# Order of the work around two norms, and halo tiles packed by two, in a two-layer encoder trunk

## The chip, the cores and the metric

The kernel is one program on all 8 cores of a Trainium2 chip, without exchange between the cores. Each core works out its own 128 of the 1024 rows. The metric is the device time of the slowest core, in microseconds (us); the median of 3 runs is given. The engines are named as in the profile: PE is TensorE, DVE is VectorE, ACT is ScalarE, POOL is GpSimd and SP is SyncE, which here only issues transfers.

## The reference

Two layers on x (1024 rows of 1024 channels), all in float32. Each of four sub-layers adds to the residual stream: h = h + rms_norm(f(rms_norm(h))). The sub-layers, in order:

1. a gated mixer: z = gelu(hn @ w_in + b_in), 4096 wide, is split into u and v; v is layer-normed and mixed over blocks of 128 rows; (u * mixed) @ w_out;
2. a feed-forward: gate, up = hn @ w_gate_up (2 x 2816 wide); (silu(gate) * up) @ w_down;
3. attention over a window of two chunks of 64 rows, with 16 query heads and 2 heads of keys and values, which come from h through a norm of their own and w_kv; both queries and keys are rotated (RoPE), and the softmax has a learned sink per head;
4. a feed-forward as the second.

```
def swiglu(hn, w_gate_up, w_down):
    gate, up = jnp.split(hn @ w_gate_up, 2, axis=-1)
    return (jax.nn.silu(gate) * up) @ w_down
...
    h = h + rms_norm(mix, norm_mix_post[layer])
    ff = swiglu(rms_norm(h, norm_ffn_pre[layer]), f_w_gate_up[layer], f_w_down[layer])
    h = h + rms_norm(ff, norm_ffn_post[layer])
```

## The kernel before

**Rows of a core.** A core has 128 own rows (tile "o"), and in the first layer also 64 rows ahead of them (tile "h", the halo), since the attention of the second layer looks back at their keys and values. Everything up to the keys is computed for both.

**Arithmetic.** A product in float32 is made of three passes of a faster type (fp32r): weights and rows are split into a high part (rounded by ACT: WH, and XS, HS, XQ or OS for rows) and a low part (the rest, by DVE: WL). `own_pass` (line 592) multiplies high rows by high weights, low rows by high weights and high rows by low weights; `halo_pass` (line 599) has both parts of the halo's rows side by side, and needs two passes. A matmul covers 128 x 512. Keys are computed in plain float32 from XK, without parts (lines 898 and 904).

**Weights** come in 99 units of 1 MB (4 matmuls a pass). SP issues them in order into a ring of buffers `raw`; `hi` on ACT (line 1052) and `lo` on DVE (line 1356) split each, four units ahead of TensorE. `half_lo` (line 1361) is a `lo` in two halves. Two more buffers of the ring lie over tiles that are used earlier: the unit U_MORE may be issued once the halo's part of the second norm is done, the next (the third of the attention's output weights) once the keys are rotated (`sp.wait_ge(k_rot, 4)`). SP issues in program order, so whatever comes later waits for this one as well.

**Order.** Each engine has its own instruction list, written out by hand, and engines wait for each other on semaphores.

- Feed-forward: 11 slabs of 256 hidden columns. A slab takes two units (gate and up columns side by side); then ACT applies silu, and DVE the gate (own rows line 1591; halo rows `halo_gate`, line 1574). `hidden_transposes` (lines 751 and 753) turns the tiles of the slab before, so that hidden columns lie on partitions: two own tiles and, in the first layer, two halo tiles that are filled up with zeros to 128 rows. ACT and DVE copy them into HS in two parts (lines 1113, 1433 and 1435). The down projection (`ffn_down`) accumulates in two banks of 512 columns. In the last of its 11 units both banks are in turn.
- Norms: `norm(1)`, then the second (after the first feed-forward), third (after the attention) and fourth (the end). `square_own` (line 1082) sums the squares of each bank on ACT, GpSimd makes the root (lines 529, 534 and 537), `gain_own` (line 1415) multiplies by the gain, `residual` (line 1427) adds to h. For the next sub-layer h is transposed by `norm_transposes` (line 729) in two groups of four tiles of 128 x 128, each in a PSUM bank; `xt_hi` (line 1108) and `xt_lo` (line 1373) make the two parts from there, and `square_h` (line 1069) sums squares for the next root, which only scales the products. At the third norm the first half of the residual comes in two quarters, and the first two transposes wait for the first quarter alone (`quarter_new`, `quarter_tr`).
- After the second norm: TensorE runs three quarters of the halo's keys, the first group of transposes, the rest of the halo's keys, the second group, the own keys, and the first two query units. DVE makes XK from the transposes (`keys_rows`, line 1393), then the halo's keys (`halo_keys`: sum, rotation; lines 1630 to 1656), the low rows of the queries (`xt_lo(2, "q", ...)`), a weight split, the own keys, a weight split, and the rotation of the queries, whose last line is 1639.
- `keep_busy` (line 893) issues matmuls whose result isn't used, in places where TensorE waits.
- After the third norm: two groups of transposes, then slab 0 of the second feed-forward, whose first unit takes the passes one by one (`first_own_pass`, `x_there`) as their rows come. On ACT the order is `xt_hi` for both groups, `square_h`, weights, first silu. On DVE the order is `half_lo`, `xt_lo`, `half_lo`, `xt_lo`, then a wait for the root, and weight splits.

Of the kernel before, what the change touches and what calls it, by code (L numbers as in the profile page):

```python
# [24 lines left out]
P = 128  # L25
D = 1024
S = 1024
KT = D // P
CHUNK = 64
HALO = CHUNK  # L30
TOK = P + HALO
# [10 lines left out]
BANK = 512  # L42
# [3 lines left out]
UK = 4  # L46
UNIT = UK * BANK
N_V = GMLP_HALF // BANK
N_U = GMLP_HALF // BANK
# [11 lines left out]
U_G1 = U_O + 4  # L61
# [17 lines left out]
S_G1 = S_Q + 2  # L79
# [62 lines left out]
def split(u):  # L142

    assert u != U_KV
    return u - (u > U_KV)
# [48 lines left out]
def build_trunk(nc, x_own, x_halo, weights, gains, gains_t, b_slabs, ln_gb, ws_first, ws_second, bs,  # L194
# [14 lines left out]
    WH = [sb(f"WH{r}", [P, UNIT], F32R) for r in range(NW)]  # L209
# [201 lines left out]
    def chunk(c):  # L411
        return slice(c * CHUNK, (c + 1) * CHUNK)
# [12 lines left out]
    with nc.Block() as block:  # L425
# [161 lines left out]
        def _(pe):  # L587


            def own_pass(x, part, w, u, tiles, width, first=None, last=None):  # L590
                for slot, k, dst in tiles:
                    mm = nc.tensor.matmul(dst, own_part(x, k, part), w[split(u) % NW][:, slot * width:(slot + 1) * width],  # L592
                                          start=k == first, stop=k == last)
                return mm
# [11 lines left out]
            def with_xs(tiles):  # L606
                return [t + (XS,) for t in tiles]

            def slab_own(j, u, x=XS, norm=None, es=range(2), midway=lambda: None, before_low=lambda: None):
                for e in es:  # L610
                    tiles = slab_tiles(j % 2, e)
                    if norm is None:
                        pe.wait_ge(w_hi, split(u + e) + 1)
                        own_pass(x, 0, WH, u + e, tiles, BANK, first=0)
                    else:
                        first_own_pass(norm, e, x, u + e, tiles, BANK)
                        if e == 0:
                            pe.wait_ge(w_lo, split(u) + 1)
                            own_pass(x, 0, WL, u, tiles, BANK)
                            x_there(*norm, e)  # L620
                            own_pass(x, 1, WH, u, tiles, BANK).then_inc(unit_done, 1)
                            continue
                        x_there(*norm, e)
                    own_pass(x, 1, WH, u + e, tiles, BANK)
                    if e == 0:
                        midway()
                    pe.wait_ge(w_lo, split(u + e) + 1)
                    if e == 1:
                        before_low()
                    own_pass(x, 0, WL, u + e, tiles, BANK, last=KT - 1).then_inc(unit_done, 1)  # L630
# [82 lines left out]
            def norm_transposes(n, t, pieces=range(2)):  # L713
                r = rows["h" if t == "h" else "o"]
                src = h_tile[t]
                for q, (view, ks) in enumerate(xt_banks(n, t)):
                    if q not in pieces:
                        continue
                    if n == 0:
                        pe.wait_ge(x_loaded[t], 16)  # L720
                    elif n == 3 and q == 0:
                        pe.wait_ge(quarter_new, 1)
                    else:
                        pe.wait_ge(h_new, Y_BEFORE[n, t] + q + 1)
                    for i, k in enumerate(range(ks.start, ks.stop)):
                        if n == 3 and q == 0 and i == 2:
                            mm.then_inc(quarter_tr, 1)
                            pe.wait_ge(h_new, Y_BEFORE[n, t] + 1)
                        mm = nc.tensor.transpose(view[:, i, :], src[0:r, k * P:(k + 1) * P], ident[0:r, 0:r])  # L729
                    mm.then_inc(x_tr, 1)  # L730
# [11 lines left out]
            def hidden_transposes(e):  # L742
                if e < H_F[1]:
                    pe.wait_ge(hidden, e + 1)
                else:
                    pe.wait_ge(proj_free, read_out(S_G1 + e - H_F[1]))
                view, _, n, tok = hid_psum(e)
                r = e % 2 if e < N_U else (e - N_U) % N_G % 2
                for i in range(n):
                    dst = view[:, i // 2, i % 2, :] if e < N_U else view[:, i, :]  # L750
                    mm = nc.tensor.transpose(dst[:, 0:P], u_own[r][:, i * P:(i + 1) * P], ident[:, :])  # L751
                    if tok > P:
                        mm = nc.tensor.transpose(dst[:, P:2 * P], u_pad[r][:, i * P:(i + 1) * P], ident[:, :])  # L753
                mm.then_inc(hid_tr, 1)

            def mix(s):
# [12 lines left out]
            def down_own(n, u, slots, x, last_k, midway=lambda: None, before_low=lambda: None):  # L769
                tiles = [(i, k, ps[:, ACC[n][0] + o, :]) for i, (k, o) in enumerate(slots)]  # L770
                pe.wait_ge(w_hi, split(u) + 1)
                own_pass(x, 0, WH, u, tiles, BANK, first=0)
                before_low()
                own_pass(x, 1, WH, u, tiles, BANK)
                midway()
                pe.wait_ge(w_lo, split(u) + 1)
                for tile in tiles:
                    mm = own_pass(x, 0, WL, u, [tile], BANK, last=last_k)
                    if tile[1] == last_k and tile[0] < UK - 1:

                        mm.then_inc(acc_first, 1)
                mm.then_inc(unit_done, 1)

            def down_halo(n, u, slots, last_k):
                tiles = [(i, k, ps[:, ACC[n][1] + o, :], HS) for i, (k, o) in enumerate(slots)]
# [123 lines left out]
            first, second = [range(ks.start, ks.stop) for _, ks in xt_banks(2, "o")]  # L909
            pe.wait_ge(loaded[RAW[U_KV][0]], 16 * RAW[U_KV][1])  # L910
            pe.wait_ge(x_scaled, 3)
            keys_of_halo(range(6))
            norm_transposes(2, "o", [0])
            keys_of_halo(range(6, KT)).then_inc(keys_halo, 1)
            norm_transposes(2, "o", [1])
            pe.wait_ge(xk_ready, 1)
            keys(first, slice(0, P), own_keys, first[0], second[-1])
            pe.wait_ge(xk_ready, 2)
# [110 lines left out]


            keep_busy(0, BUSY_NORM)
            norm_transposes(3, "o")
            for c in range(N_G):
                bank_free(S_G1 + c)
                slab_own(S_G1 + c, U_G1 + 2 * c, norm=(3, "o") if c == 0 else None)
                if c >= 1:
                    pe.wait_ge(hs_lo, H_F[1] + max(c - 2, 0))
                    hidden_transposes(H_F[1] + c - 1)
# [3 lines left out]
        def _(act):  # L1042
# [47 lines left out]
            def xt_hi(n, t, q):  # L1090
                view, ks = xt_banks(n, t)[q]
                if t == "q":

                    act.wait_ge(xk_ready, q + 1)
                elif n == 3 and q == 0:
                    act.wait_ge(quarter_tr, 1)
                else:
                    act.wait_ge(x_tr, XT_BEFORE[n, t] + q + 1)
                if t == "h":
                    act.wait_ge(x_scaled, n + 1)  # L1100
                    nc.scalar.activation(xs_part(n, t, ks, 0), xt_scaled[n], ACT.Copy).then_inc(x_hi, 1)
                    return
                act.wait_ge(gain_t_loaded, 16)
                dst = xs_part(n, t, ks, 0)
                for i, k in enumerate(range(ks.start, ks.stop)):
                    if n == 3 and q == 0 and i == 2:
                        act.wait_ge(x_tr, XT_BEFORE[n, t] + 1)
                    nc.scalar.activation(dst[:, i, :], view[:, i, :], ACT.Copy, scale=gain_t[:, GAIN[n, t], k:k + 1]).then_inc(x_hi, 1)  # L1108
# [241 lines left out]
        def _(dve):  # L1350
# [66 lines left out]
            def residual(n, t):  # L1417

                dve.wait_ge(y_root, TILE[n, t] - 1)
                dve.wait_ge(y_gain, Y_BEFORE[n, t] + (1 if t == "h" else 2))  # L1420
                columns = [slice(0, D)] if t == "h" else [half_of(o) for o in own_halves(n)]
                if n == 3:

                    columns = [slice(0, BANK // 2), slice(BANK // 2, BANK), columns[1]]
                for i, c in enumerate(columns):
                    dst = xn_own if n == 4 else h_tile[t]
                    nc.vector.scalar_tensor_tensor(out=dst[:, c], in0=tmp[t][:, c], scalar=y_rstd[t][:, 0:1], in1=h_tile[t][:, c],  # L1427
                                                   op0=ALU.mult, op1=ALU.add).then_inc(quarter_new if n == 3 and i == 0 else h_new, 1)

            def hidden_lo(e):  # L1430
                dve.wait_ge(hs_hi, e + 1)
# [139 lines left out]
            def halo_gate(c):  # L1571
                r = c % 2
                dve.wait_ge(act_halo, N_V + N_U + c + 1)
                nc.vector.scalar_tensor_tensor(out=u_halo[r][:, 0:256], in0=u_halo[r][:, 256:BANK], scalar=h_rstd["h"][:, 0:1],
                                               in1=u_halo[r][:, 0:256], op0=ALU.mult, op1=ALU.mult).then_inc(hidden, 1)

            def ffn(layer):
                base, s0 = (U_G0, U_G1)[layer], (S_G0, S_G1)[layer]
# [119 lines left out]
                nc.vector.tensor_tensor(own_part(OS, slice(4 * tg, 4 * tg + 4), 1), ps[:, OUT_T[tg], :].rearrange("p (t m) -> p t m", t=4),  # L1698
                                        f(own_part(OS, slice(4 * tg, 4 * tg + 4), 0)), ALU.subtract).then_inc(os_lo, 1)

            halo_keys()
            xt_lo(2, "q", 0)
            xt_lo(2, "q", 1)
            lo(U_Q + 2)
            own_keys()
            lo(U_Q + 3)
# [133 lines left out]
```

## Time and profile before

| | us |
|---|---|
| median of 3 runs | 447.13 (446.51 to 447.36) |
| the profiled execution | 446.82 |
| its span, from the first to the last instruction, slowest core | 445.0 |
| spans of the 8 cores | 442.4 to 445.0 |
| PE busy | 432.8 (97%), 2054 matmuls |
| DVE busy | 341.1 (77%) |
| ACT busy | 281.1 (63%) |
| POOL busy | 33.4 (7%) |
| transfers | 110.19 MB, 248 GB/s on average |

A time in the rows below is counted from the first instruction of the span. In a timeline row the first number is the start, the second how long the group of equal instructions took from the first start to the last end, and xN how many they are; a bracket gives how long the engine had been idle before it, and what ended that. PEld is the load of weights into TensorE, which runs ahead of the matmul. The line is one of the kernel before. Sixteen instructions of the plain float32 keys are eight products, each in two.

### The profile page before, as it was taken

The numbers are of one execution on the slowest core, as the hardware profiler recorded it, in microseconds if no ns is written. First come the engines' busy times: TensorE is split into PE (matmuls) and PEld (weight loads), VectorE is DVE, ScalarE is ACT, GpSimd is POOL, SyncE is SP. The second block draws the span as 40 slices with busy tenths as digits, with TensorE's granted clock in tenths as the row PEclk, the third lists the DMA queues.
The fourth block names the chain that finished last, engine by engine and source line by source line (L and its number), as shares of the span: only waits on it lengthen the run. The fifth ranks groups of instructions, "written<-read, shape, count | busy, mean of one in ns | idle before, by whom it ended". The sixth has DMA issues, their size and how long they took to land.

```text
span 445.0 us, 5383 instructions; the slowest of 8 cores (442.4 to 445.0 us)
## 1 busy us (share of the span) xinstructions
PE 432.8 (97%) x2054; PEld 348.6 (78%) x2054; DVE 341.1 (77%) x371; ACT 281.1 (63%) x339; POOL 33.4 (7%) x53
## 2 busy tenths in 40 slices
PE   8899999999999999999999999989999999999994
PEld 7588887777887788888888888867767788888883
DVE  2859779999656969667666555479887999999872
ACT  3888666554446776665655644484777987777751
POOL 3302020000010600000000000030000100000000
PEclk9999999999999999999999999999999999999999
DMA  8999978955832599966556666520899899999931
GB/s 198 345 339 334 320 283 253 314 194 189 285 137 94 189 282 320 294 231 244 190 194 232 238 219 252 189 96 0 261 324 344 307 309 338 343 343 343 348 141 47
DMA packets 16957, 110.19 MB, mean 248 GB/s; under 512 B 2506, under 2 KB 2506, under 8 KB 4388
## 3 DMA queue, kind: packets, MB, share of 16 engines
q1 hardware_dynamic: 16740, 109.78, 72.7%
q8 instruction: 16, 0.26, 0.2%
q10 hardware_dynamic: 192, 0.07, 0.1%
q14 instruction: 9, 0.07, 0.0%
HBM read 109.32 MB, written 0.52 MB: 247 GB/s over the span
## 4 chain that ended last, share of the span: by engine, by line
PE 86%; DVE 5%; DMA 4%; ACT 3%; issue 1%; POOL 0%; SPq 0%; DVEq 0%; POOLq 0%; ACTq 0%
PE ps L592 56%; PE ps L599 23%; DMA raw<-weights 4%; DVE WL L1356 2%; PE ps L751 1%; PE ps L753 1%; PE ps L729 1%; PE ps L763 1%; ACT prob L1310 1%; ACT xn_own L1082 1%; DVE h_own L1427 1%; PE ps L766 1%; DVE XS L1373 1%; PE ps L972 0%; ACT XS L1108 0%
## 5 line engine op out<-in xcount | busy, mean ns | idle before, releaser
L1356 DVE TENSOR_TENSOR WL<-raw,WH 128x2048 fp32r<-128x2048 f32 x94 | 213.8, 2286 | 46.9 <-ACT WH L1052 45.6
L1052 ACT ACTIVATE WH<-raw 128x2048 fp32r<-128x2048 f32 x96 | 183.3, 1915 | 55.4 <-PE ps L592 50.8
L592 PE MATMUL ps<-WH,XS 128*128 128x512 f32 x480 | 121.1, 393 | 0.9 <-ACT WH L1149 0.8
L592 PEld LDWEIGHTS ps<-WH,XS 128*128 128x128 f32 x480 | 89.1, 188 | 19.9 <-ACT WH L1149 1.1
L592 PE MATMUL ps<-WL,XS 128*128 128x512 f32 x240 | 65.3, 391 | 1.1 <-DVE WL L1441 1.1
L592 PE MATMUL ps<-WH,HS 128*128 128x512 f32 x240 | 59.6, 390 | 0.0
L592 PEld LDWEIGHTS ps<-WL,XS 128*128 128x128 f32 x240 | 45.0, 188 | 11.7 <-DVE WL L1441 2.2
L592 PEld LDWEIGHTS ps<-WH,HS 128*128 128x128 f32 x240 | 44.9, 188 | 9.3
L599 PE MATMUL ps<-WH,XS 128*128 128x512 f32 x152 | 42.7, 400 | 0.1
L599 PE MATMUL ps<-WL,XS 128*128 128x512 f32 x152 | 41.4, 392 | 0.2
L599 PEld LDWEIGHTS ps<-WL,XS 128*128 128x128 f32 x152 | 28.3, 188 | 7.2 <-DVE WL L1356 1.5
L1123 ACT ACTIVATE shift<-ps 64x512 f32<-64x512 f32 x19 | 11.3, 595 | 34.3 <-PE ps L592 34.2
L599 PEld LDWEIGHTS ps<-WH,XS 128*128 128x128 f32 x152 | 27.5, 188 | 6.5 <-issue 0.8
L592 PE MATMUL ps<-WL,HS 128*128 128x512 f32 x120 | 32.4, 391 | 0.0
L592 PEld LDWEIGHTS ps<-WL,HS 128*128 128x128 f32 x120 | 22.4, 188 | 4.7
L599 PE MATMUL ps<-WH,HS 128*128 128x512 f32 x76 | 20.9, 396 | 0.0
L599 PE MATMUL ps<-WL,HS 128*128 128x512 f32 x76 | 20.3, 389 | 0.0
L599 PEld LDWEIGHTS ps<-WL,HS 128*128 128x128 f32 x76 | 14.3, 188 | 3.0
L599 PEld LDWEIGHTS ps<-WH,HS 128*128 128x128 f32 x76 | 13.9, 188 | 3.4 <-issue 0.8
L529 POOL TENSOR_SCALAR y_ms_h<-y_ssq_h 64x1 f32<-64x1 f32 x2 | 0.4, 183 | 200.3 <-ACT xn_halo L1073 200.3
L1247 ACT ACTIVATE u_own<-ps,h_rstd_o 128x256 f32<-128x256 f32 x22 | 10.4, 474 | 7.0 <-PE ps L592 6.7
L1113 ACT ACTIVATE HS<-ps 128x384 fp32r<-128x384 f32 (+2 forms) x26 | 12.6, 485 | 3.4 <-PE ps L753 3.4
(177 smaller groups left out, 421.0 us busy)
## 6 DMA issues: line engine op xcount, KB each, us to landing
raw<-weights SPq DMA_DIRECT2D x98, 1024.0 KB, 10.3
ln<-ln_gb SPq DMA_DIRECT2D x4, 512.0 KB, 16.3
g_post<-gains SPq DMA_DIRECT2D x4, 512.0 KB, 9.0
raw<-weights SPq DMA_DIRECT2D x2, 512.0 KB, 9.6
h_own<-x_own SPq DMA_DIRECT2D x1, 512.0 KB, 5.5
y<-xn_own SPq DMA_DIRECT2D x2, 256.0 KB, 2.1
h_halo<-x_halo SPq DMA_DIRECT2D x1, 256.0 KB, 6.6
ws<-ws_first SPq DMA_DIRECT2D x1, 256.0 KB, 21.6
```

The costliest lines, as they stand in the source:

```text
L592: mm = nc.tensor.matmul(dst, own_part(x, k, part), w[split(u) % NW][:, slot * width:(slot + 1) * width], start=k == first, stop=k == last)
L599: mm = nc.tensor.matmul(dst, x[:, k, P:2 * P], w[split(u) % NW][:, slot * width:(slot + 1) * width], start=k == first, stop=k == last)
L729: mm = nc.tensor.transpose(view[:, i, :], src[0:r, k * P:(k + 1) * P], ident[0:r, 0:r])
L751: mm = nc.tensor.transpose(dst[:, 0:P], u_own[r][:, i * P:(i + 1) * P], ident[:, :])
L753: mm = nc.tensor.transpose(dst[:, P:2 * P], u_pad[r][:, i * P:(i + 1) * P], ident[:, :])
L763: nc.tensor.matmul(ps[:, MIX, c], ws[:, g, :], v_own[:, g * GROUP:(g + 1) * GROUP], start=True, stop=True)
L766: mm = nc.tensor.matmul(ps[chunk(e), MIX + 1, c], ws[0:CHUNK, g, 0:CHUNK], v_next[s % 2][:, c], start=True, stop=True)
L1052: nc.scalar.activation(WH[split(i) % NW][:, :], raw[r][:, :], ACT.Copy).then_inc(w_hi, 1)
L1113: nc.scalar.activation(hid_hs(e, slice(0, tok)), view[..., 0:tok], ACT.Copy).then_inc(hs_hi, 1)
L1123: nc.scalar.activation(shift[e % 2][:, :], ps[HALO:P, 2 + j % 2, :], ACT.Copy).then_inc(shifted, 1)
L1247: nc.scalar.activation(u_own[c % 2][:, 0:256], ps[:, j % 2, 0:256], ACT.Silu, scale=h_rstd["o"][:, 0:1]).then_inc(act_own, 1)
L1356: nc.vector.tensor_tensor(WL[split(i) % NW][:, :], raw[RAW[i][0]][:, :], f(WH[split(i) % NW][:, :]), ALU.subtract).then_inc(w_lo, 1)
```

## The change

1. `down_own`: in the unit in which both banks are in turn (the last of each feed-forward), all three passes of the first bank run before those of the second.
2. `residual`, `norm_transposes`: the quarters of the third norm are used at the second as well. ACT's wait on the shared semaphore counts 2 instead of 1.
3. TensorE at the second norm: all of the halo's keys, then both groups of transposes.
4. DVE at the second norm: both `xt_lo(2, "q", ...)` ahead of `halo_keys()`.
5. TensorE at the third norm: the second group of transposes goes behind the first high pass of slab 0.
6. First feed-forward: `halo_gate` writes its two chunks of 128 columns below each other on partitions 0 to 63 and 64 to 127 of one tile, and `hidden_transposes` turns this tile with one transpose instead of two.

```
             def slab_own(...)
...
                         first_own_pass(norm, e, x, u + e, tiles, BANK)
                         if e == 0:
+                            behind_first()
                             pe.wait_ge(w_lo, split(u) + 1)
...
             def norm_transposes(n, t, pieces=range(2)):
-                    elif n == 3 and q == 0:
-                        pe.wait_ge(quarter_new, 1)
+                    elif t == "o" and n in (2, 3) and q == 0:
+                        pe.wait_ge(quarter_new, n - 1)
...
             def hidden_transposes(e):
                     mm = nc.tensor.transpose(dst[:, 0:P], u_own[r][:, i * P:(i + 1) * P], ident[:, :])
-                    if tok > P:
+                    if e < N_U:
                         mm = nc.tensor.transpose(dst[:, P:2 * P], u_pad[r][:, i * P:(i + 1) * P], ident[:, :])
+                if e >= N_U and tok > P:
+                    mm = nc.tensor.transpose(view[:, :, P:TOK], u_pad[r][:, 0:P], ident[:, :].rearrange("p (k t) -> p k t", k=2))
                 mm.then_inc(hid_tr, 1)
...
             def down_own(...)
                 pe.wait_ge(w_hi, split(u) + 1)
+                if slots[0][1] != slots[-1][1]:
+
+                    for part in (tiles[:UK // 2], tiles[UK // 2:]):
+                        own_pass(x, 0, WH, u, part, BANK, first=0)
+                        own_pass(x, 1, WH, u, part, BANK)
+                        pe.wait_ge(w_lo, split(u) + 1)
+                        own_pass(x, 0, WL, u, part, BANK, last=last_k).then_inc(acc_first if part[0][0] == 0 else unit_done, 1)
+                    return
...
-            keys_of_halo(range(6))
-            norm_transposes(2, "o", [0])
-            keys_of_halo(range(6, KT)).then_inc(keys_halo, 1)
-            norm_transposes(2, "o", [1])
+            keys_of_halo(range(KT)).then_inc(keys_halo, 1)
+            norm_transposes(2, "o")
...
-            norm_transposes(3, "o")
+            norm_transposes(3, "o", [0])
             for c in range(N_G):
                 bank_free(S_G1 + c)
-                slab_own(S_G1 + c, U_G1 + 2 * c, norm=(3, "o") if c == 0 else None)
+                if c == 0:
+                    slab_own(S_G1, U_G1, norm=(3, "o"), behind_first=lambda: norm_transposes(3, "o", [1]))
+                else:
+                    slab_own(S_G1 + c, U_G1 + 2 * c)
...
             def residual(n, t):
-                if n == 3:
-
-                    columns = [slice(0, BANK // 2), slice(BANK // 2, BANK), columns[1]]
+                quarters = t == "o" and n in (2, 3)
+                if quarters:
+
+                    first = columns[0]
+                    middle = (first.start + first.stop) // 2
+                    columns = [slice(first.start, middle), slice(middle, first.stop), columns[1]]
...
             def halo_gate(c):
-                nc.vector.scalar_tensor_tensor(out=u_halo[r][:, 0:256], in0=u_halo[r][:, 256:BANK], scalar=h_rstd["h"][:, 0:1],
-                                               in1=u_halo[r][:, 0:256], op0=ALU.mult, op1=ALU.mult).then_inc(hidden, 1)
+                for k in range(2):
+                    op = nc.vector.scalar_tensor_tensor(out=u_pad[r][chunk(k), 0:P], in0=u_halo[r][:, 256 + k * P:256 + (k + 1) * P],
+                                                        scalar=h_rstd["h"][:, 0:1], in1=u_halo[r][:, k * P:(k + 1) * P], op0=ALU.mult, op1=ALU.mult)
+                op.then_inc(hidden, 1)
...
-            halo_keys()
             xt_lo(2, "q", 0)
             xt_lo(2, "q", 1)
+            halo_keys()
             lo(U_Q + 2)
```

## Rows read from the trace of the kernel before

**Rows 1.** Stretches: us; each engine's busy us (instructions), PE to POOL; clock, DMA share, GB/s.

```profile
154.00:245.00 91.00, 91.00 (x422) 75.36 (x421) 65.05 (x69) 56.27 (x60) 0.93 (x2) 1.00 0.74 251
292.40:300.83 8.43, 7.19 (x42) 4.96 (x42) 6.03 (x8) 7.44 (x14) 4.01 (x8) 1.00 0.33 126
300.83:314.47 13.64, 12.82 (x57) 9.79 (x55) 13.43 (x33) 8.01 (x13) 0.50 (x1) 1.00 0.12 45
352.00:415.00 63.00, 63.00 (x288) 51.65 (x287) 60.62 (x46) 50.54 (x46) 0.00 (x0) 1.00 1.00 338
439.00:445.00 6.00, 0.24 (x2) 0.00 (x0) 2.70 (x4) 1.09 (x4) 1.00 (x3) 0.87 0.23 87
```

**Rows 2.** Chain of waits, first feed-forward: start us, length us, what.

```profile
163.25 0.11 PE ps L751
...
163.68 0.93 PE ps L599 x4
```

**Rows 3.** Timeline, VectorE, first feed-forward: start, us, engine, line, operation [idle before].

```profile
160.91 0.47 DVE L1574 SCALAR_TENSOR_TENSOR u_halo<-u_halo,h_rstd_h 64x256 f32<-64x256 f32 x1
```

**Rows 4.** Timeline around the second norm: end of feed-forward to second key rows.

```profile
295.22 1.07 PE L592 MATMUL ps<-WL,HS 128*128 128x512 f32 x4
...
295.87 0.60 ACT L1082 ACTIVATE xn_own<-ps 128x512 f32<-128x512 f32 x1 [0.30 <-PE ps L592]
...
296.21 1.52 PE L904 MATMUL ps<-raw,XK 128*64 128x256 f32 x12
...
296.45 0.59 ACT L1082 ACTIVATE xn_own<-ps 128x512 f32<-128x512 f32 x1
...
298.17 1.41 DVE L1427 SCALAR_TENSOR_TENSOR h_own<-t_own,y_rstd_o,h_own 128x512 f32<-128x512 f32 x2 [0.22 <-POOL y_rstd_o L537]
...
298.97 0.66 PE L729 MATMUL ps<-ident,h_own 128*128 128x128 f32 x4 [1.24 <-DVE h_own L1427]
...
300.14 0.66 PE L729 MATMUL ps<-ident,h_own 128*128 128x128 f32 x4
...
300.83 0.69 DVE L1393 TENSOR_TENSOR XK<-ps,gain_t 128x512 f32<-128x512 f32 x1 [0.48 <-PE ps L729]
```

**Rows 5.** Timeline of TensorE in the queries; last, the weight transfer in the chain.

```profile
306.91 3.01 PE L592 MATMUL ps<-WH,XQ 128*128 128x512 f32 x12 [0.82 <-DVE XQ L1373]
...
314.52 0.46 PEld L941 LDWEIGHTS ps<-ident,qrot 128*128 128x128 f32 x4 [0.17 <-DVE qrot L1639]
...
310.23 6.96 DMA raw<-weights
```

**Rows 6.** Timeline around the third norm, to the first hidden transposes after it.

```profile
343.88 1.54 DVE L1427 SCALAR_TENSOR_TENSOR h_own<-t_own,y_rstd_o,h_own 128x256 f32<-128x256 f32 x3 [0.24 <-POOL y_rstd_o L537]
...
345.48 0.66 PE L729 MATMUL ps<-ident,h_own 128*128 128x128 f32 x4 [0.23 <-DVE h_own L1427]
...
345.66 0.88 ACT L1108 ACTIVATE XS<-ps,gain_t 128x128 fp32r<-128x128 f32 x2
...
346.94 0.38 ACT L1108 ACTIVATE XS<-ps,gain_t 128x128 fp32r<-128x128 f32 x1
...
348.01 0.77 POOL L529 TENSOR_SCALAR h_ms_o<-h_ssq_o 128x1 f32<-128x1 f32 x1 [4.17 <-ACT xn_own L1069]
...
348.33 0.21 ACT L1069 ACTIVATION_READ_ACCUMULATOR xn_own<-h_own 128x1 f32 x1
...
348.95 0.26 POOL L534 TENSOR_SCALAR h_ms_o<-h_ssq_o,h_ms_o 128x1 f32<-128x1 f32 x1 [0.17 <-POOL h_ms_o L529]
...
349.82 0.76 PEld L592 LDWEIGHTS ps<-WH,XS 128*128 128x128 f32 x4 [0.43 <-DVE XS L1373]
...
349.88 6.70 DVE L1356 TENSOR_TENSOR WL<-raw,WH 128x2048 fp32r<-128x2048 f32 x3
...
356.50 0.48 DVE L1591 SCALAR_TENSOR_TENSOR u_own<-ps,h_rstd_o,u_own 128x256 f32<-128x256 f32 x1
...
357.22 0.38 PE L751 MATMUL ps<-ident,u_own 128*128 128x128 f32 x2
```

More of the change, by code:

```diff
@@ L607, in with_xs, with slab_own @@
                 return [t + (XS,) for t in tiles]
-            def slab_own(j, u, x=XS, norm=None, es=range(2), midway=lambda: None, before_low=lambda: None):
+            def slab_own(j, u, x=XS, norm=None, es=range(2), midway=lambda: None, before_low=lambda: None, behind_first=lambda: None):
                 for e in es:
@@ L725, in norm_transposes @@
                     for i, k in enumerate(range(ks.start, ks.stop)):
-                        if n == 3 and q == 0 and i == 2:
+                        if t == "o" and n in (2, 3) and q == 0 and i == 2:
                             mm.then_inc(quarter_tr, 1)
@@ L776, in down_own @@
                 pe.wait_ge(w_lo, split(u) + 1)
[L777 to L782, printed above, removed]
+                own_pass(x, 0, WL, u, tiles, BANK, last=last_k).then_inc(unit_done, 1)
             def down_halo(n, u, slots, last_k):
@@ L1095, in xt_hi @@
                 elif n == 3 and q == 0:
-                    act.wait_ge(quarter_tr, 1)
+                    act.wait_ge(quarter_tr, 2)
                 else:
@@ L1427, in residual @@
                     nc.vector.scalar_tensor_tensor(out=dst[:, c], in0=tmp[t][:, c], scalar=y_rstd[t][:, 0:1], in1=h_tile[t][:, c],
-                                                   op0=ALU.mult, op1=ALU.add).then_inc(quarter_new if n == 3 and i == 0 else h_new, 1)
+                                                   op0=ALU.mult, op1=ALU.add).then_inc(quarter_new if quarters and i == 0 else h_new, 1)
             def hidden_lo(e):
```

## The prediction

> **What bounds the kernel.** I read the table of the cores first (442.4 to 445.0 us, granted clock 0.996 to 0.998 on all): no core stands out, and the profile is of the slowest. Next, the busy time by stretches [rows 1]: in the first feed-forward (154 to 245 us) and in the second (352 to 415) TensorE is busy for every microsecond, so each instruction taken out of its stream there is time won. Between 292.4 and 300.8, around the second norm, it is busy for 7.19 of 8.43 us, and from 300.83 to 314.47 it is VectorE that has no room: 13.43 of 13.64 us. Then the chain of waits: TensorE's lines, but for two places in the second norm, where it runs through VectorE and then a weight transfer, and a short one in the third. So the change has three currencies: TensorE's instructions in the feed-forward, VectorE's start at the second norm, and at the third whatever comes late.
>
> The profiled run took 446.82 us for a span of 445.0; the median of the runs is 447.13. I work out a difference in the span and take it from the median.
>
> **Halo tiles packed by two (TensorE in the first feed-forward).** Each of the 11 hidden slabs had four transposes, two own and two halo. In the chain they stand from 163.25 to 163.68 [rows 2]: 0.43 us, 0.1075 each. The change leaves three of the same width: 11 x 0.1075 = 1.18 us less. Bounds: if the packed one, which writes two runs of 64 columns, lasts as long as the two that it replaces, 0; nothing suggests more than 1.18. I take 1.18, since the columns that stream are as many as in any other transpose of this line. On VectorE one gate of 0.47 us [rows 3] becomes two of half the columns: nothing more at best, 0.47 more at worst. It ends at 161.38 and its transposes begin at 163.25, 1.87 us later, and VectorE is busy for only 65 of 91 us in this stretch [rows 1]; without that cover it would cost at most 11 x 0.47 = 5.2 us. I count 0. The two following squares and copies read what they read before.
>
> **Bank by bank in the last unit of each feed-forward.** Before, the bank that is read first was complete after 10 of 12 matmuls, now after 6, so four matmuls earlier (0.93 us for four [rows 2]). ScalarE squares it, then the other. At the second norm it was free at 295.57 (it waited 0.30 us to 295.87 [rows 4]), so the first square now runs 295.57 to 296.17. The second needs the last matmul, which ends at 295.22 + 1.07 = 296.29, and started at 296.45 only because the first was still running [rows 4]. It now starts at 296.32: 0.13 us earlier, and with it GpSimd's root and the residual, from 298.17 to 298.04. Bounds 0 and 0.17. The low-weight matmuls come 0.9 us earlier in the unit, but their weights were split long before: VectorE had nothing to do but wait there. The same pair stands once more at the end of the program, with the same overlap; there the 0.13 goes straight into the end.
>
> **Second norm.** (a) The first half of the residual goes in two quarters. The trace has this form at the third norm: from the start S of the residual, three pieces take 1.54 us against 1.41 for two [rows 4, 6], and the second half's transposes start at S + 1.60 and take 0.66 [rows 6]. (b) All of the halo's keys go ahead of the transposes. Twelve of their sixteen instructions took 1.52 us from 296.21 [rows 4]; four more bring them to some 298.2, where TensorE would idle anyway until the transposes, which began at 298.97 after 1.24 us of nothing. They no longer stand between the two groups of transposes: the second group began at 300.14 although its half was there at 299.6. With S = 298.04 it now begins at 299.64 and ends at 300.30. VectorE's second key-row operation, which sat idle 0.48 us until 300.83 [rows 4], starts at 300.34: 0.49 us earlier, of which the quarters cost 0.13, the squares give 0.13 and the missing wait gives the rest. From there VectorE runs without a gap, so everything of its own moves by 0.49.
>
> (c) The queries' low rows go ahead of the halo's keys on VectorE. TensorE had waited 0.82 us for them at 306.91 [rows 5]; they will now be ready at about 304.4, before it asks. TensorE gets ahead by 0.2 (own keys start earlier) + 1.0 to 1.2 us. But what is late next is VectorE: the first queries' rotation is behind both key rotations, two weight splits and its own products, all of the same length in either order. It ended at 314.47 and TensorE stood 0.17 us for it at 314.52 [rows 5]. It now ends at 313.98, and TensorE, there at about 313.2, stands some 0.8 us. So of 1.3 us only 0.49 is kept.
> The queue of transfers says the same. The fourth key rotation releases a weight load at 310.23, which takes 6.96 us to land [rows 5]; ScalarE rounds it ahead of the exponentials in its order, and the chain runs through these to the transposes of the probabilities. The halo's rotations move behind the low rows, the own ones stay last, so the release moves by 0.49, to 309.74, no more. The value for the halo and the mask rows wait on the halo's keys as well: ready at 306.5 against 310.3, no stall. Term: 0.49. Bounds: 0 (the load lands when it did) and 1.3 (TensorE keeps all).
>
> **Third norm.** The transposes of the second half move behind the first high pass. Before, they ran at 345.48 to 346.14, ahead of it. The high pass needs four roundings of ScalarE, whose fourth starts at 345.66 and lasts 0.38 like the last of them [rows 6]: it ends at 346.04, so the fourth matmul goes in at 346.07 and the transposes at 346.30, to 346.96. They are 0.82 us late. TensorE itself gains nothing, for it next waits (0.43 us, until 349.82) for low rows that VectorE makes after a weight split, in the same order at the same time [rows 6]. Queued on ScalarE behind the second half's roundings are the two squares, a weight and the first silu; behind the squares is GpSimd's root, and VectorE waits for the root ahead of three weight splits and the first gate. That gate ends at 356.98, and TensorE's first hidden transposes start at 357.22, in step [rows 6]: no room is left there.
> How much of the 0.82 comes through? The last square ended at 348.33 + 0.21 = 348.54, yet GpSimd's second operation started at 348.95, behind a first of 0.77 us [rows 6] that lay under a VectorE split. With squares ending at 349.36 the first operation starts at 348.83, after that split's end, and the second follows the square at 349.40: 0.45 late. The gate then ends at 357.43, and with some 0.17 us from release to first matmul TensorE starts at 357.60, 0.38 late; I take 0.40 lost. Bounds: 0.2 (all 0.24 us of distance is slack) and 0.82 (the delay undamped). Later slabs don't add to it: VectorE gains on TensorE from slab to slab.
> The Trainium skill says why the 0.77 was so long (GPSIMD Engine Reference, Key points): GpSimd shares its SBUF interfaces with VectorE and contends with VectorE instructions that have two SBUF inputs. The split of line 1361 is one, the low rows of line 1373 with one input in PSUM are not, and the 0.26 us of the operation at 348.95 beside the latter agrees. Were the roots held up by the latter too, the loss would be 0.8 and the sum 1.0.
>
> **Sum.** -1.18 (packing) - 0.49 (second norm) - 0.13 (end) + 0.40 (third norm) = -1.40 us: a span of 443.6, and 447.13 - 1.40 = 445.7, 0.31% faster.
>
> **Rivals.**
> A, the third norm's delay costs nothing, since the distance at 357 is slack or ScalarE catches up: 445.3. For: only the last wait counts. Against: TensorE and VectorE meet there within 0.24 us.
> B, the second norm gives nothing. The freed load is one of several at once and 6.96 us long, and its landing may hang on the others; then the exponentials stay where they are. -1.18 - 0.13 + 0.40 = -0.91: 446.2. Against: all loads in question are released after it.
> C, the packed transpose costs what two did: -0.22: 446.9. Against: four equal spacings of 0.1075 for own and halo tiles alike.
> D, the delay of the third norm comes through undamped (0.82): -0.98: 446.15.
> E, slower: TensorE's clock falls in the new pause of 0.8 us ahead of the first queries' transposes. At the end of the program it does so after TensorE has stopped: mean 0.87 over the last 6 us [rows 1], that is, 1.56 of the 6 at the lower level. If it did here, and the work up to the probabilities (314 to 323) ran at 1.2 instead of 2.4 GHz, 9 us of it would take 4.5 more: 450.2. It decides from 2.8 us at the lower level on. Against: a pause of 1.24 us at 297.7 left the clock at 1.00 [rows 1, 4], and the change shortens that one.
> The Trainium skill (TensorE: Matmul & The Clock Gate, Loop structure matters more than you think) warns of an engine gone cold when it waits between matmuls; it is rival E's rule, and no row here shows it for pauses as short as these.
>
> **Chances.** Forecast 0.50, A 0.15, B 0.12, C 0.08, D 0.10, E 0.05. A measurement of this kernel tells from no change what lies beyond 0.2%, 0.89 us, so faster means under 446.24. That takes in A, nine tenths of the forecast, and about half of B and D: 0.71. C, and the rest of these: 0.24. E: 0.05. The forecast alone reaches from 444.9 to 446.4; with the cases of small gain, and somewhat more at both ends for what a repeated measurement moves (446.51 to 447.36 before), 444.7 to 446.9.
>
> **What would show it.** Slabs of the first feed-forward shorter by 0.11 us each, three transposes in a row. The residual of the second norm 0.13 nearer to the last matmul, the second key-row operation without an idle time, no wait for low rows of the queries, but one of 0.6 to 0.9 us for the rotated queries. The release of the weight load 0.49 nearer to the last matmul of the feed-forward. At the third norm the squares 0.8 us later after the residual, the three splits 0.45, and ahead of the first hidden transposes a stall of 0.4. I am wrong if that stall is missing or over 0.8, if the exponentials don't move, or if any stretch shows a clock under 1.00 that had none.

## The result, and the profile after

The change took 446.06 us (median of 20 runs, 445.2 to 447.65) against 446.79 (20 runs, 446.08 to 448.0) for the kernel before, timed beside it: ratio 0.9984, 95% interval 0.9976 to 0.9991, that is 0.73 us less (0.40 to 1.07). It is faster, since the interval lies under 1, but by less than the 0.2% that I had called the bound of what can be told. Timed once more in a later series (e5, below) it came to 0.9965 (0.9952 to 0.9977), 1.56 us less (1.03 to 2.15). The forecast was 1.40 less. In some runs, of either kernel, cores of one die or of both show a granted clock of 0.97 or less and take 8 us longer or more; ratios and the medians beside them leave these runs out, distances leave out these cores, and where too few other runs are left no ratio is given. The profiled run has a span of 444.4 us, on core 7, which began its matmuls 1.3 to 1.8 us later than the others; so times are compared below as distances inside one core, not from the start of the span.

The table is the median over the eight cores of distances between rows. Its columns scatter by 0.03 us at most over the cores, but for the two rows that give their lowest and highest core.

| stretch | before | after | forecast |
|---|---|---|---|
| first hidden transpose to the halo's transposes of the second norm | 128.63 | 127.63 | -1.18 |
| halo's keys (end of the feed-forward) to the residual | 1.95 | 1.83 | -0.13 |
| residual to the end of the queries' rotation | 16.30 | 15.92 | -0.36 |
| rotation to the second transposes of probabilities (lowest to highest core) | 8.27 to 8.82 | 8.23 to 8.88 | 0 |
| from there to the third residual | 20.60 | 20.59 | 0 |
| third residual to the end of the first gate | 13.09 | 13.68 | +0.45 |
| gate to the first matmul behind the hidden transposes | 0.37 | 0.30 | |
| from that matmul to the fourth residual, median (lowest to highest core) | 83.60 (83.55 to 83.76) | 83.45 (83.43 to 83.63) | -0.13 |

By these, each core is 1.13 us shorter: -1.00 - 0.50 + 0.52 - 0.15. Between the first two rows lie 4.49 us, 4.51 after, which the sum leaves out. The 0.15 is the least sure of the four, since that row scatters by 0.2 us; the part of it from the last matmul to the residual, 2.27 us before and 2.14 after, is the same on every core within 0.01 us.

The chain of waits of the changed kernel, one slab of the first feed-forward (start, length, what), beside [rows 2]:

```profile
226.02 0.22 PE ps L752 x2
226.24 0.11 PE ps L756
226.35 0.94 PE ps L599 x4
227.28 1.84 PE ps L592 x8
```

Three transposes stand in a row, 0.33 us in all where there were 0.43. The same view of the kernel before, the rest of the slab in [rows 2] and the same place in the next one:

```profile
164.61 1.81 PE ps L592 x8
...
168.68 0.94 PE ps L599 x4
169.62 1.84 PE ps L592 x8
```

The timeline of the changed kernel around the second norm, beside [rows 4]:

```profile
295.74 0.60 ACT L1089 ACTIVATE xn_own<-ps 128x512 f32<-128x512 f32 x1
295.83 0.61 PE L592 MATMUL ps<-WL,HS 128*128 128x512 f32 x2
...
296.37 1.95 PE L910 MATMUL ps<-raw,XK 128*64 128x256 f32 x16
296.48 0.60 ACT L1089 ACTIVATE xn_own<-ps 128x512 f32<-128x512 f32 x1
...
298.20 1.54 DVE L1437 SCALAR_TENSOR_TENSOR h_own<-t_own,y_rstd_o,h_own 128x256 f32<-128x256 f32 x3 [0.24 <-POOL y_rstd_o L537]
...
298.74 0.84 PE L730 MATMUL ps<-ident,h_own 128*128 128x128 f32 x4 [0.42 <-DVE h_own L1437]
...
299.66 1.52 DVE L1400 TENSOR_TENSOR XK<-ps,gain_t 128x512 f32<-128x512 f32 x2
...
299.79 0.66 PE L730 MATMUL ps<-ident,h_own 128*128 128x128 f32 x4 [0.22 <-DVE h_own L1437]
```

The first square starts as soon as ScalarE is free and the second 0.04 us behind the last matmul, 0.6 long as before; all 16 instructions of the halo's keys run while VectorE and GpSimd make the residual; the two groups of transposes follow each other, and both key-row operations stand in one group: 1.52 us for two of 0.69, so 0.14 between them, where VectorE had been idle for 0.48. The queries, beside [rows 5]:

```profile
305.79 2.88 PE L592 MATMUL ps<-WH,XQ 128*128 128x512 f32 x12
...
314.17 0.65 PE L945 MATMUL ps<-ident,qrot 128*128 128x128 f32 x4 [0.65 <-DVE qrot L1651]
```

No wait for low rows any more, and the new one ahead of the rotated queries is 0.65 us of TensorE. The granted clock stays at 1.00 on all eight cores from 303 to 325 us. At the third norm, beside [rows 6]:

```profile
343.02 1.55 DVE L1437 SCALAR_TENSOR_TENSOR h_own<-t_own,y_rstd_o,h_own 128x256 f32<-128x256 f32 x3 [0.23 <-POOL y_rstd_o L537]
...
345.58 0.60 PE L730 MATMUL ps<-ident,h_own 128*128 128x128 f32 x4
...
346.21 1.14 ACT L1115 ACTIVATE XS<-ps,gain_t 128x128 fp32r<-128x128 f32 x4 [1.03 <-PE ps L730]
...
347.23 0.65 ACT L1076 ACTIVATE xn_own<-h_own 128x512 f32<-128x512 f32 x1
...
348.05 0.19 POOL L529 TENSOR_SCALAR h_ms_o<-h_ssq_o 128x1 f32<-128x1 f32 x1 [5.06 <-ACT xn_own L1076]
...
348.36 0.21 ACT L1076 ACTIVATION_READ_ACCUMULATOR xn_own<-h_own 128x1 f32 x1
...
348.68 0.27 POOL L534 TENSOR_SCALAR h_ms_o<-h_ssq_o,h_ms_o 128x1 f32<-128x1 f32 x1 [0.43 <-ACT xn_own L1076]
...
349.61 6.70 DVE L1363 TENSOR_TENSOR WL<-raw,WH 128x2048 fp32r<-128x2048 f32 x3 [0.69 <-POOL h_rstd_o L537]
...
356.22 0.48 DVE L1603 SCALAR_TENSOR_TENSOR u_own<-ps,h_rstd_o,u_own 128x256 f32<-128x256 f32 x1
...
356.84 0.41 PE L752 MATMUL ps<-ident,u_own 128*128 128x128 f32 x2 [0.32 <-DVE u_own L1603]
```

ScalarE sits idle 1.03 us for the second half's transposes, the squares come late, GpSimd's first operation is now only 0.19 long, the splits wait 0.69 for the root, and TensorE stands 0.32 us ahead of the hidden transposes where it had come in step.

### The profile page after: what moved, and what is told of

It reads as the page before. It is cut to its first block, busy times and chain, and to the rows that moved or that the text cites. A ratio compares the mean times of both kernels' runs of the same rounds, so it can differ in the third digit from the quotient of the medians.

```text
span 444.4 us, 5373 instructions; the slowest of 8 cores (441.8 to 444.4 us)
## 1 busy us (share of the span) xinstructions
PE 432.5 (97%) x2043; PEld 347.3 (78%) x2043; DVE 344.0 (77%) x383; ACT 281.1 (63%) x339; POOL 30.0 (7%) x53
## 4 chain that ended last, share of the span: by engine, by line
PE 87%; DVE 7%; DMA 2%; ACT 1%; issue 1%; POOL 0%; SPq 0%; DVEq 0%; POOLq 0%; ACTq 0%
PE ps L592 55%; PE ps L599 23%; DVE WL L1363 4%; DMA raw<-weights 2%; PE ps L899 2%; PE ps L752 2%; PE ps L730 1%; PE ps L766 1%; PE ps L966 1%; PE ps L769 1%; ACT XS L1115 0%; PE ps L959 0%; PE ps L976 0%; DVE XQ L1380 0%; PE ps L646 0%
```

## The experiments

**e1: the third norm as before, the rest of the change**

```
-            norm_transposes(3, "o", [0])
+            norm_transposes(3, "o")
...
-                if c == 0:
-                    slab_own(S_G1, U_G1, norm=(3, "o"), behind_first=lambda: norm_transposes(3, "o", [1]))
...
+                slab_own(S_G1 + c, U_G1 + 2 * c, norm=(3, "o") if c == 0 else None)
```

> The changed kernel with the third norm's transposes in the order of before (both groups ahead of slab 0); every other part of the change stays. Theory 1 (the order at the third norm costs, by squares that come late): the stretch from the start of the third residual to the first matmul behind the first hidden transposes, 13.46 us before and 13.98 after (medians over the cores), is 13.46 again, and the ratio to the kernel before goes from 0.9984 to about 0.9972 (another 0.5 us off). Rival 1 (the 0.52 comes from another part, or is made up for later): the stretch stays over 13.8, or it falls and the ratio stays at 0.998.

Measured: 445.95 us, ratio 0.9965 (0.9953 to 0.9977), beside 447.57 of the kernel before in that series. The stretch is 13.48 us, and every other is that of the changed kernel, within its scatter. So the 0.52 belongs to this part alone, and nothing later pays it back: the rest of the list, 83.48 us to the fourth residual, is as long as with it.

**e7: the third norm's order alone, on the kernel before**

```
-            norm_transposes(3, "o")
+            norm_transposes(3, "o", [0])
...
+                    slab_own(S_G1, U_G1, norm=(3, "o"), behind_first=lambda: norm_transposes(3, "o", [1]))
```

> The kernel before with the third norm's order alone. Theory 1: from the third residual to the first matmul behind the hidden transposes 13.98 us instead of 13.46, all else as before, ratio 1.0012 (0.5 us slower). Rival 1 (its cost exists only beside the other parts): 13.46, ratio 1.000.

Measured: ratio 1.001 (1.0 to 1.0021), stretch 13.99, no other moved beyond its scatter. Theory 1 from the other side: this part costs 0.52 us by the stretch. The interval of the time holds that cost and touches 1, so the time alone does not show it.

**e2: the packed halo tiles alone**

```
-                    if tok > P:
+                    if e < N_U:
...
+                    mm = nc.tensor.transpose(view[:, :, P:TOK], u_pad[r][:, 0:P], ident[:, :].rearrange("p (k t) -> p k t", k=2))
...
```

The part left out is `halo_gate` as the change has it.

> The kernel before with the packed halo tiles alone. Theory 1 (TensorE's time in the first feed-forward is won one to one): first hidden transpose to the halo's transposes of the second norm 127.63 us instead of 128.63, every later stretch as before, ratio 0.9978 (1.0 us off). Rival 2 (what is won there is lost at the waits of the second norm, since weight transfers keep their own time): the same 127.63, but up to 0.6 us more from the queries' rotation to the second transposes of probabilities on every core, ratio 0.999 to 1.000.

Measured: ratio 0.9984 (0.9974 to 0.9994), 0.7 us less, with 1.0 inside the interval. The stretch is 127.63, the others are those of before within their scatter, and the distance from the rotation to the second transposes of probabilities is 8.27 to 8.77 us (before 8.27 to 8.82). Rival 2 falls: nothing that is won in the feed-forward is lost at the transfers.

**e3: the changed kernel with the squares between the two halves' roundings**

```
-            for q in range(2):
-                xt_hi(3, "o", q)
-            square_h(3, "o")
+            xt_hi(3, "o", 0)
+            square_h(3, "o")
+            xt_hi(3, "o", 1)
```

> The changed kernel; on ScalarE the third norm's squares go between the roundings of the first and of the second half, where ScalarE sat idle for 1.03 us. Theory 1 (the late squares, by GpSimd's root and VectorE's wait for it, are the whole cost): VectorE's splits start 5.95 us after the residual's start instead of 6.59, the gate ends at 13.05 instead of 13.68, and the stretch to the first matmul behind the hidden transposes is 13.4 to 13.5 (after 13.98), ratio 0.997. Rival 1b (the late second half of the transposes costs by itself, by late high rows and a wait of TensorE in slab 0): the stretch stays over 13.8.

Measured: ratio 0.9972 (0.9959 to 0.9985); gate at 12.88, stretch 13.47. The timeline of e3:

```profile
342.80 1.54 DVE L1437 SCALAR_TENSOR_TENSOR h_own<-t_own,y_rstd_o,h_own 128x256 f32<-128x256 f32 x3 [0.24 <-POOL y_rstd_o L537]
...
344.83 0.65 ACT L1076 ACTIVATE xn_own<-h_own 128x512 f32<-128x512 f32 x1
...
346.06 1.16 ACT L1115 ACTIVATE XS<-ps,gain_t 128x128 fp32r<-128x128 f32 x4
346.28 1.41 POOL L534 TENSOR_SCALAR h_ms_o<-h_ssq_o,h_ms_o 128x1 f32<-128x1 f32 x1 [0.44 <-ACT xn_own L1076]
346.43 1.21 DVE L1368 TENSOR_TENSOR WL<-raw,WH 128x1024 fp32r<-128x1024 f32 x1
...
347.77 0.55 POOL L537 TENSOR_TENSOR h_rstd_o<-h_ms_o,half 128x1 f32<-128x1 f32 x1
...
348.60 6.68 DVE L1363 TENSOR_TENSOR WL<-raw,WH 128x2048 fp32r<-128x2048 f32 x3
...
355.20 0.47 DVE L1603 SCALAR_TENSOR_TENSOR u_own<-ps,h_rstd_o,u_own 128x256 f32<-128x256 f32 x1
```

The second half is still transposed behind the high pass, and its roundings end as late as in the change; only the squares are early. VectorE's splits start 5.80 us after the residual (342.80) without waiting for the root, and the whole 0.52 is gone. So the late squares are the cause, not the late second half (rival 1b). One of GpSimd's operations lasts 1.41 us here, under the split at 346.43, and it does no harm since the root is needed only at 348.6.

**e4: the changed kernel, VectorE waits for the root behind two splits instead of ahead of them**

```
-            dve.wait_ge(h_root, TILE[3, "o"] + 1)
             for i in range(2, NW):
                 lo(U_G1 + i)
+            dve.wait_ge(h_root, TILE[3, "o"] + 1)
```

> The changed kernel; VectorE waits for the third norm's root behind the splits of units 2 and 3 instead of ahead of them. Theory 1: the splits no longer wait and start 5.95 us after the residual's start; GpSimd's root is held up under the first split (as one operation was 1.96 us under another), but the silu that needs it comes later anyway; gate at 13.1, stretch 13.4 to 13.5. Rival 1c (GpSimd, held up by both splits, becomes the new wait): the root lands after the second split, silu and gate come late, stretch over 14.

Measured: gate at 13.69, stretch 14.00; no gain. The timeline of e4:

```profile
349.56 4.67 POOL L534 TENSOR_SCALAR h_ms_o<-h_ssq_o,h_ms_o 128x1 f32<-128x1 f32 x1 [0.43 <-ACT xn_own L1076]
349.70 4.48 DVE L1363 TENSOR_TENSOR WL<-raw,WH 128x2048 fp32r<-128x2048 f32 x2
...
354.31 0.55 POOL L537 TENSOR_TENSOR h_rstd_o<-h_ms_o,half 128x1 f32<-128x1 f32 x1
...
354.90 2.29 DVE L1363 TENSOR_TENSOR WL<-raw,WH 128x2048 fp32r<-128x2048 f32 x1 [0.71 <-POOL h_rstd_o L537]
354.94 1.28 ACT L1254 ACT_TABLE_LOAD   x1 [1.87 <-POOL h_rstd_o L537]
...
357.11 0.48 DVE L1603 SCALAR_TENSOR_TENSOR u_own<-ps,h_rstd_o,u_own 128x256 f32<-128x256 f32 x1
```

My theory missed here and rival 1c named the mechanism, and its number (over 14) was met to the hundredth, not beyond it: GpSimd's operation on one column starts at 349.56 and ends at 354.23, with both splits of VectorE lying over it, and silu, table load and gate wait behind. The wait ahead of the splits is what lets the root through.

**e5: the change once more**

> The changed kernel once more, timed beside the three others of this series. The stretches of its trace add up to 1.13 us less on every core (1.25 with the mean wait for the weights of the exponentials), against a measured 0.73 (0.40 to 1.07). Theory 2 (the sum of the stretches is right, the timing scatters): a ratio near 0.9973. Rival 2 (something that varies from run to run takes part of it back on the slowest core): 0.9984 again.

Measured: 445.48 us, ratio 0.9965 (0.9952 to 0.9977), against 0.9984 (0.9976 to 0.9991) the first time. All stretches are those of the first trace within 0.01 us, apart from the wait for the weights: 8.23 to 8.48 us from rotation to probabilities. The sum of the stretches, 1.13, lies just outside the first interval and inside the second. So the two timings lie on either side of it. This one does not bear out rival 2, but it does not rule it out for the first, whose low gain has no cause that a trace shows.

**e6: the changed kernel, halo's keys ahead of the queries' low rows again**

```
+            halo_keys()
             xt_lo(2, "q", 0)
             xt_lo(2, "q", 1)
-            halo_keys()
```

> The changed kernel with the halo's keys back ahead of the queries' low rows on VectorE, so that part alone is undone. Theory 3 (this part wins nothing, VectorE's chain to the rotated queries is as long in either order): start of the halo's keys to the end of the rotation 17.75 us as in the changed kernel (18.25 before), and to the second transposes of probabilities 25.98 on the cores without a wait for weights; TensorE waits 0.7 us for low rows instead of for the rotation. Rival 3 (the order gives the queries their gain): 26.4 or more.

Measured (one run, so no ratio): keys to rotation 17.75 us, to the probabilities 26.03 on the cores that had their weights in time (25.98 in the change). The timeline of e6:

```profile
305.72 3.02 PE L592 MATMUL ps<-WH,XQ 128*128 128x512 f32 x12 [0.61 <-DVE XQ L1380]
...
313.44 0.60 PE L945 MATMUL ps<-ident,qrot 128*128 128x128 f32 x4
```

TensorE waits 0.61 us for low rows and nothing for the rotation; in the change it is the other way round. Moving the low rows ahead only moves the pause, and is worth 0.05 us.

**e8: e1 with fewer fillers**

```
-BUSY_PROBS = 11
+BUSY_PROBS = 8
```

> The kernel of e1_third_back (third norm as before, the rest of the change) with 8 filler matmuls instead of 11 ahead of the first transposes of probabilities. Theory 4 (behind the rotation it is now TensorE's own list, filler included, that sets the time on cores whose weights landed in time): rotation to second transposes of probabilities 7.6 to 8.2 instead of 8.24 on those cores, unchanged (8.4 to 9.2) on the cores that wait for the transfer; ratio 0.996 to 0.9965. Rival 4 (ScalarE's exponentials set it, the filler only fills): 8.24 on every core and TensorE idle instead of filling.

Measured: 445.60 us, ratio 0.9971 (0.9959 to 0.9982). From rotation to probabilities 8.23 to 8.34 us on seven cores and 8.81 on the one that waited. Theory 4 was wrong. The timeline of e8, core 1:

```profile
316.45 1.99 PE L899 MATMUL ps<-XQ 128*128 128x512 f32 x8
...
318.37 0.69 DVE L1702 TENSOR_TENSOR prob<-prob,a_inv 128x512 f32<-128x512 f32 x1
...
319.12 0.66 PE L966 MATMUL ps<-ident,prob 128*128 128x128 f32 x4 [0.69 <-DVE prob L1702]
```

TensorE runs out of filler and sits idle 0.69 us until VectorE has the probabilities. So rival 4 holds: the chain through rotation, scores and exponentials sets this stretch, and the fillers only cover it. Note what the times can't tell: this kernel has the third norm of before, and by its trace is 0.5 us shorter there, yet in the same series the change took 445.48 us (e5).

**e9 and e10: the low rows of the third norm's second half ahead of half a weight split**, on e3 and on e1

```
             xt_lo(3, "o", 0)
-            half_lo(U_G1 + 1, 1)
             xt_lo(3, "o", 1)
+            half_lo(U_G1 + 1, 1)
```

> The kernel of e3_squares_first, and on VectorE the low rows of the third norm's second half go ahead of the second half of a weight split. Theory 5 (with early squares the gate has 0.3 us to spare, so TensorE's wait for low rows, some 0.2 us in slab 0, can now be won): the stretch from the third residual to the first matmul behind the hidden transposes 13.2 to 13.3 (13.47 in e3, 13.98 in the change), ratio to the kernel before 0.996 to 0.9965. Rival 5 (VectorE's gate is late again and TensorE waits there for what it won): 13.45.

> The kernel of e1_third_back (third norm's transposes and squares as before) with the same move of the low rows on VectorE. Here the gate has little to spare. Theory 5: TensorE wins some 0.2 us in slab 0 and gives back all but 0.1 at the hidden transposes: stretch 13.3 to 13.4, ratio 0.9962 to 0.997. Rival 5b (the full 0.2 stays): 13.25.

Measured, by the traces alone: stretch 14.02 us in e9 and 14.09 in e10. Both lose 0.5 to 0.6 us where I expected a gain. The timeline of e9:

```profile
342.57 1.54 DVE L1437 SCALAR_TENSOR_TENSOR h_own<-t_own,y_rstd_o,h_own 128x256 f32<-128x256 f32 x3 [0.24 <-POOL y_rstd_o L537]
...
345.83 1.16 ACT L1115 ACTIVATE XS<-ps,gain_t 128x128 fp32r<-128x128 f32 x4
...
347.02 1.13 DVE L1380 SCALAR_TENSOR_TENSOR XS<-ps,gain_t,XS 128x128 fp32r<-128x128 f32 x4 [0.74 <-ACT XS L1115]
348.06 1.22 DVE L1368 TENSOR_TENSOR WL<-raw,WH 128x1024 fp32r<-128x1024 f32 x1
...
349.19 6.69 DVE L1363 TENSOR_TENSOR WL<-raw,WH 128x2048 fp32r<-128x2048 f32 x3
...
355.80 0.48 DVE L1603 SCALAR_TENSOR_TENSOR u_own<-ps,h_rstd_o,u_own 128x256 f32<-128x256 f32 x1
```

Theory 5 counted TensorE's wait and forgot VectorE's own list. With the late transposes of e9 the low rows are now waited for (0.74 us) in place of being made after the split had filled the time, and everything behind, the gate too, is as late. Rival 5 had the place right, a late gate on VectorE, and the loss far too small. In e10 the rows are there in time, but now the half split lies over GpSimd's operation:

```profile
344.95 1.21 DVE L1365 TENSOR_TENSOR WL<-raw,WH 128x1024 fp32r<-128x1024 f32 x1
345.03 1.26 POOL L534 TENSOR_SCALAR h_ms_o<-h_ssq_o,h_ms_o 128x1 f32<-128x1 f32 x1 [0.43 <-ACT xn_own L1073]
...
346.96 6.69 DVE L1360 TENSOR_TENSOR WL<-raw,WH 128x2048 fp32r<-128x2048 f32 x3 [0.80 <-POOL h_rstd_o L537]
```

1.26 us instead of 0.26, and the splits wait 0.80 for the root.

**A version shorter than both kernels by its trace** is e1: 13.48 instead of 13.98 us at the third norm, all else equal, 1.63 us less than before by the stretches (e3 comes to the same). In time, 0.9965 for e1 and 0.9972 for e3 differ from 1, but their intervals set them apart neither from each other nor from the change's 0.9965 and 0.9984.

## Why the prediction was right or wrong

1. **What bounds the kernel**: held. Where TensorE was busy for every microsecond, a removed instruction shortened the program (e2), and around the second norm it was VectorE's start that counted (its chain from the keys to the rotation moved by 0.50 us; e6 changed TensorE's waits and not this chain).
2. **Packing, -1.18**: right in kind, mis-sized: 1.00 in the traces, 0.091 us for each transpose instead of 0.1075. The transposes themselves give 0.107 (0.33 for three). What is missing stands behind them: the twelve matmuls that follow take 0.94 + 1.84 us in the slabs after, while before about every second slab had 0.93 + 1.81. A slab with its 40 matmuls and transposes takes 9.53 or 9.56 us before and 9.45 after. I had read one group of before, of the faster kind [rows 2], and taken its neighbours as given. Why the next matmuls ran closer behind a group of four in about every second slab stays open. The gate on VectorE cost 0.70 instead of 0.47 us and nobody waited, as forecast.
3. **Bank by bank, -0.13 twice**: right. 0.12 at the second norm, and at the end 0.13 between last matmul and residual, the part of the 0.15 that is clear of scatter. No run has this part alone, but the three kernels without it (before, e2, e7) all have 2.27 us there, and every kernel with it 2.14 or 2.15.
4. **Second norm, -0.49**: 0.50 (0.12 + 0.38) up to the rotation, and 0.55 up to the probabilities on cores without a wait for weights (26.53 to 25.98 us from the halo's keys). That the reordered low rows win nothing up to the rotation, since VectorE's chain is as long in either order, is borne out by e6. The quarters and the order of the halo's keys were not run apart; their share is read from the timelines. TensorE's new wait was forecast at some 0.8 us and was 0.65. The release of the weight load moved with the rotations, by 0.51 us, but the load's length is less fixed than the one row of 6.96 us made it look: the distance from rotation to probabilities differs by up to 0.65 us from core to core, before and after, and up to 1.0 in other runs (9.23 us in e4). On four of the eight cores before, and five after, the load was no limit. On the others ScalarE began to round these weights 6.64 to 7.01 us behind the release before and 6.51 to 7.06 after, so the landing moved with the release. Rival B is out.
5. **Third norm, +0.40**: right in sign, place and chain, mis-sized: 0.52. The squares came 0.89 us later after the residual instead of 0.82, and GpSimd's second operation followed them by 0.11 us, not 0.04; together the 0.14 between 0.45 and the 0.59 by which splits and gate are late. Of the distance of 0.37 us between gate and matmul only 0.07 was slack. Rivals A and D are out: 0.52 is neither nothing nor 0.82, and what damped it is what the forecast said, GpSimd's first operation, which was 0.77 long under a split and is 0.19 beside low rows.
6. **Rival C** (no gain from packing) is out by the 1.00 us of e2. **Rival E** (the clock) is out: the granted clock is 1.00 in the stretch of the queries, with the new pause of 0.65 us in it.
7. **The sum**: -1.40 forecast, -1.13 by the stretches, of which 0.18 is the packing's size and 0.12 the third norm's, less 0.03 that the others won beyond their terms. Measured 0.73 and 1.56 less, in two series. The forecast time, 445.7, lies 0.36 us under the first median and its range holds both. That it came so near is in part luck: it was taken from a median of 447.13, and the kernel before took 446.79 when timed beside the change, so 0.34 us of the 1.07 between 447.13 and 446.06 is not the change's. But I gave 0.71 to a gain beyond 0.2%, and the first measurement has it at 0.16%: with terms of 0.5 us and either sign, a sum that clears such a bound by 0.5 us deserved less.

The rule of the Trainium skill (GPSIMD Engine Reference, Key points: GpSimd shares its SBUF interfaces with VectorE, and contends with VectorE instructions that have two SBUF inputs) agrees with these rows: the same operation on one column took 0.26 us beside low rows read from PSUM, 1.26 and 1.41 us under a half split, 4.67 us under two whole ones. Not every overlap costs: in the trace of the change the root's last operation (line 537) started at 300.94, 0.16 us ahead of a half split, and took its usual 0.55 us.

## What to carry to other kernels

Before moving work behind something "that waits anyway", list what is queued behind it on every engine: here the move gained TensorE nothing, and delayed, over two squares, a root and three weight splits, a gate that was 0.07 us from being the limit 10 us later. A reordering is worth what the engine with no room wins by it; handing another engine its input sooner only moves its pause. And keep tiny GpSimd operations on a critical chain out from under VectorE instructions that read two SBUF tensors: an early input is worth more than a removed wait.

## What was not expected of the hardware

- GpSimd's operation on one column of 128 partitions did not slip in between two VectorE splits that follow each other: it took 4.67 us under both (e4), as long as the two together (4.48), although beside low rows it needs 0.26. It is not always held so long. In the kernel before, ahead of the first feed-forward:

```profile
147.49 4.49 DVE L1356 TENSOR_TENSOR WL<-raw,WH 128x2048 fp32r<-128x2048 f32 x2
...
147.70 2.48 POOL L537 TENSOR_TENSOR h_rstd_h<-h_ms_h,half 64x1 f32<-64x1 f32 x1
```

  This one ends at 150.18, some 0.4 us behind the end of the first split and 1.8 ahead of the end of the second. What decides between the two cases stays open.
- A transpose of float32, 128 x 128, taken out of a row of four saved 0.091 us, 0.016 less than its spacing of 0.107 in that row.
- A weight load of 1 MB that is released at the same point of the list on every core put the second transposes of the probabilities between 0 and 1.0 us later, from core to core and run to run.
